# Order of the first input loads in a four-layer hybrid backbone: first w_in tile in two pieces, gate matrices behind x

### What does this kernel compute?

```python
sh1, sc1, g1, sh2, sc2, g2 = ada_mod(cond, w_ada[l], b_ada[l])   # silu(cond) @ w + b
h = x * (1 + sc1) + sh1
proj = h @ w_in_ab[j]
xa, ga, ub, vb = jnp.split(proj, 4, axis=-1)
ya, h_f, h_b = lru_mixer(xa, ga, ...)   # conv width 4, gates, scan in both directions, times gelu(ga)
yb = sgu_mixer(ub, vb, ...)
mix = jnp.concatenate([ya, yb], axis=-1) @ w_out_ab[j]
x = layer_norm(ALPHA * x + g1 * mix, ...)
# then the squared-ReLU MLP; odd layers mix by a 2-D DFT instead
```

### What does the change do?

The weights of the first two w_in tiles are laid out on the host by channel group (four pieces of 1024 columns, each 8 x 128) in both even layers. In the first layer the first piece of the first tile is loaded alone, as step `ldp`; the first channel group's projection waits for this piece only. The gate matrices now wait in GpSimd's queue for all of x of unit 0, and the other three pieces of the tile (`ldr`) and the second tile follow them. The load of x of unit 1, which waits for the whole first tile, so waits for `ldr`.

```diff
     def start_tiles():
-        first = [o.load("w_in_ab", 0, 0)]
+        t0 = o.ring()
+        o.step("ldp", t0, ("w_in_ab", 0, 0))
         o.step("gw", 0, 0)
-        t = o.ring()
-        o.step("ldx", t, ("w_in_ab", 0, 1))
-        first.append(t)
-        return first
+        o.step("ldr", t0, ("w_in_ab", 0, 0))
+        return [t0, o.load("w_in_ab", 0, 1)]
...
+    def piece(tile, c4):
+
+        return RING[:, tile.slot, c4 * 1024:(c4 + 1) * 1024].rearrange("p (k n) -> p k n", k=8)
...
             elif k == "xa":
                 l, c4, b, t, bk = a
                 q.bank(bk)
-                q.wait_ge("ld", t.uid)
-                from_h(banks[bk[0]][:], slot(t, 8), slice(c4 * 128, (c4 + 1) * 128), b, h_before(l)).then_inc(*q.mark("group_full", "xa", l, c4, b))
+                q.wait_ge(*(("ldp", t.uid) if l == 0 and b < 2 and c4 == 0 else ("ld", t.uid)))
+                from_h(banks[bk[0]][:], piece(t, c4), slice(0, 128), b, h_before(l)).then_inc(*q.mark("group_full", "xa", l, c4, b))
...
-            elif k == "ldx":
-                for kc in range(KC):
-                    q.wait_ge("x_in", kc, 0)
-                load(*a)
+            elif k == "ldp":
+                t, src = a
+                if t.before:
+                    q.wait_ge(*t.before)
+                q.run(e.dma_start(out=RING[:, t.slot, 0:1024], in_=weights[src[0]][src[1]][src[2]][:, 0:1024])).then_inc(*q.mark("ring_first", "ldp", t.uid, by=16))
+            elif k == "ldr":
+                t, src = a
+                q.run(e.dma_start(out=RING[:, t.slot, 1024:4096], in_=weights[src[0]][src[1]][src[2]][:, 1024:4096])).then_inc(*q.mark("ring%d" % t.slot, "ld", t.uid, by=16))
             elif k == "gw":
                 l, u = a
                 if l:
                     q.wait_ge(*hid_read(l - 1, u))
+                elif u == 0:
+                    for kc in range(KC):
+                        q.wait_ge("x_in", kc, 0)
...
+def _grouped(t):
+
+    t = t.copy()
+    first = t[:, 0:2].reshape(2, 2, 128, 8, 4, 128).transpose(0, 1, 2, 4, 3, 5)
+    t[:, 0:2] = first.reshape(2, 2, 128, 4096)
+    return t
```

More of the change, by code:

```diff
@@ L704 @@
     "rows_act", "rows_dve", "vnorm", "yb", "hid_sq", "hid", "four_y", "four_f", "fold",
-    "in_params", "in_cf", "in_cs", "in_gates0", "in_gates1", "in_bias", "in_chunk_b", "in_chunk_w", "in_pd1a", "in_pd1b", "in_pd2", "in_wf",
+    "ring_first", "in_params", "in_cf", "in_cs", "in_gates0", "in_gates1", "in_bias", "in_chunk_b", "in_chunk_w", "in_pd1a", "in_pd1b", "in_pd2", "in_wf",
     "in_row0", "in_row1", "in_row2", "y_out", "s_out",
@@ L914, in tensor_program @@
                 q.wait_ge("ld", t.uid)
-                from_h(banks[bk[0]][:], slot(t, 8), slice(c4 * 128, (c4 + 1) * 128), b, h_before(l)).then_inc(*q.mark("group_full", "ga", l, c4, b))
+                from_h(banks[bk[0]][:], piece(t, c4), slice(0, 128), b, h_before(l)).then_inc(*q.mark("group_full", "ga", l, c4, b))
             elif k == "gr":
@@ L1685 @@
     shared = {
-        "w_ada": _tiles(w_ada, 512), "w_in_ab": _tiles(w_in_ab, 512), "lru_w": _heads(lru_wa, lru_wx),
+        "w_ada": _tiles(w_ada, 512), "w_in_ab": _grouped(_tiles(w_in_ab, 512)), "lru_w": _heads(lru_wa, lru_wx),
         "sgu_ln_b": np.ascontiguousarray(sgu_ln_b, f32),
```

### Where does the old version spend its time?

One profiled execution on the slowest core, in us unless ns is written; L12 is line 12 of the kernel. 1 busy time (PEld: TensorE's weight loads), 2 busy tenths in 40 slices (PEclk: granted clock), 3 DMA queues, 4 the chain that ended last, 5 costly groups with the idle time before them and its releaser, 6 DMA issues.

```text
span 2215.4 us, 26710 instructions; the slowest of 8 cores (2184.8 to 2215.4 us)
## 1 busy us (share of the span) xinstructions
PE 1999.9 (90%) x11280; PEld 964.7 (44%) x11280; DVE 1121.0 (51%) x1725; ACT 841.6 (38%) x1304; POOL 201.5 (9%) x257
## 2 busy tenths in 40 slices
PE   1679799899999999999887879989999898999997
PEld 0234344344454544444433434434444454444446
DVE  0686675541237465322687667555123556542226
ACT  1673673320025453310376457433001445332014
POOL 0002001100000310000011110010000022000000
PEclk9879889899998999999998998999999898999998
DMA  9782367375653047693543325936547302332212
GB/s 196 136 143 46 60 112 135 59 131 87 105 152 81 1 80 111 105 146 55 86 76 56 61 48 95 152 59 126 93 86 190 76 6 38 58 58 50 46 29 106
DMA packets 31887, 195.88 MB, mean 88 GB/s; under 512 B 3580, under 2 KB 6164, under 8 KB 11032
## 3 DMA queue, kind: packets, MB, share of 16 engines
q0 software_dynamic: 23040, 163.85, 43.9%
q1 hardware_dynamic: 8728, 30.33, 4.0%
HBM read 351.64 MB, written 6.34 MB: 162 GB/s over the span
## 4 chain that ended last, share of the span: by engine, by line
PE 75%; DVE 12%; DMA 5%; ACT 5%; issue 2%; SPq 0%; POOL 0%; another core or an unknown queue 0%; ACTq 0%; DVEq 0%
PE pb L885 74%; DVE XS L1219 5%; DMA XS<-xin 2%; ACT BIG L1062 2%; DVE BIG L1227 2%; DMA RING<-w_ada 2%; DVE XS L1227 1%; DVE BIG L1350 1%; PE pb L1026 1%; ACT HB L1062 1%; DVE BIG L1219 1%; ACT BIG L1065 1%; DVE BIG L1224 1%; DMA BIG<-lru_w 1%; ACT L1062 1%
## 5 line engine op out<-in xcount | busy, mean ns | idle before, releaser
L885 PE MATMUL pb<-HB,RING 128*128 128x512 bf16 x3648 | 870.2, 398 | 65.3 <-ACT HB L1062 39.7
L885 PE MATMUL pb<-BIG,RING 128*128 128x512 bf16 (+1 forms) x3968 | 864.2, 375 | 11.4 <-ACT BIG L1065 7.8
L885 PEld LDWEIGHTS pb<-HB,RING 128*128 128x128 bf16 x3648 | 366.3, 101 | 538.1 <-issue 120.0
L885 PEld LDWEIGHTS pb<-BIG,RING 128*128 128x128 bf16 x3968 | 383.6, 99 | 433.3 <-issue 11.0
L1227 DVE SCALAR_TENSOR_TENSOR BIG<-pb,BIG 128x512 bf16<-128x512 f32 x384 | 264.0, 691 | 345.5 <-ACT BIG L1062 344.9
L1227 DVE SCALAR_TENSOR_TENSOR XS<-pb,MOD,XS 128x512 f32<-128x512 f32 (+1 forms) x196 | 144.2, 739 | 543.9 <-PE pb L885 543.7
L1062 ACT ACTIVATE BIG<-pb 128x512 bf16<-128x512 f32 (+1 forms) x432 | 254.8, 596 | 422.0 <-PE pb L885 405.1
L1062 ACT ACTIVATE HB<-XS 128x512 bf16<-128x512 f32 (+1 forms) x196 | 121.8, 622 | 697.7 <-DVE XS L1227 684.9
L1219 DVE TENSOR_TENSOR XS<-XS,pb 128x1024 f32<-128x1024 f32 (+1 forms) x200 | 231.7, 1173 | 12.8 <-PE pb L1026 10.0
L1062 ACT ACTIVATE HB<-XS,B2T,G2T 128x512 bf16<-128x512 f32 x168 | 127.1, 804 | 67.8 <-DVE XS L1219 67.8
L885 PE MATMUL pb<-BIG 128*128 128x512 bf16 (+4 forms) x472 | 113.7, 373 | 35.4 <-ACT BIG L1062 16.6
(11 more groups left out here) (77 smaller groups left out, 888.4 us busy)
## 6 DMA issues: line engine op xcount, KB each, us to landing
RING<-ffn_w POOLq DMA_DIRECT2D x82, 1024.0 KB, 9.7
RING<-w_ada POOLq DMA_DIRECT2D x48, 1024.0 KB, 13.3
RING<-w_in_ab POOLq DMA_DIRECT2D x16, 1024.0 KB, 10.2
RING<-w_out_ab POOLq DMA_DIRECT2D x8, 1024.0 KB, 10.9
BIG<-pd SPq DMA_DIRECT2D x4, 2048.0 KB, 17.5
BIG<-w_out_c SPq DMA_DIRECT2D x4, 2048.0 KB, 8.4
XS<-xin SPq DMA_DIRECT2D x8, 512.0 KB, 46.4
yout<-XS SPq DMA_DIRECT2D x8, 512.0 KB, 2.8
```

The source lines that it names most:

```text
L885: return q.run(e.matmul(out, lhsT=lhsT, rhs=rhs, start=start, stop=stop, **kw))
```

### How long did it take before?

| what | value |
|---|---|
| median of three runs | 2213.11 us |
| the profiled execution, its own time | 2216.98 us |
| its span (slowest core, core 0) | 2215.4 us |
| spans of the eight cores | 2184.8 to 2215.4 us |
| TensorE busy | 1999.9 us, 90% of the span |
| VectorE, ScalarE, GpSimd busy | 1121.0, 841.6, 201.5 us |
| chain that ended last | PE 75%, DVE 12%, DMA 5%, ACT 5%, issue 2% |
| granted TensorE clock, core 0 | 0.941 |

### What happened to the run time?

New time over old: 0.9957, so close to no change.

| | before | after |
|---|---|---|
| median | 2212.02 us (15 runs) | 2197.91 us (15 runs) |
| ratio, with its 95% interval | | 0.9957 (0.994 to 0.9975) |
| the profiled execution, its own time | 2216.98 us | 2208.06 us |
| its span | 2215.4 us (core 0) | 2206.5 us (core 2), 2198.4 us on core 0 |
| granted TensorE clock, core 0 | 0.941 | 0.943 |

The change makes the kernel faster by 0.43%, which is 9.5 us of 2212 (5.5 to 13.3 us by the interval). The two medians are 14.1 us apart, which is too much: the 15 times of the changed kernel lie in two groups, 8 at 2194.5 to 2197.9 us and 7 at 2202.4 to 2208.1 us, and the median is the last of the lower group.

What follows compares the result with a forecast made beforehand. The first 60 us were taken as load-bound, TensorE from about 138 us. x about 9 us earlier, mostly lost waiting for w_ada tile six, leaves about 2.5 us: 2210.5 us, range 2203 to 2217.

Steps and rivals of the forecast that it cites:

- the landing time of w_ada tile six: First layer's start: 11.0 MB behind x from 49.7 us take 37 to 39 us, so tile six lands at 86.5 to 89 us.
- x earlier by about 9 us: Start of the kernel: 2.6 MB fewer ahead of x, so x is complete near 49.5 us instead of 58.16 us.
- The first piece: First quarter of the first w_in tile: should land about 2 us after the last w_ada tile (39.32 us), not at 48.00 us.
- The price of 281 GB/s: Load rate from one 2.10 MB tile taking 7.45 us; makes the 2.6 MB removed ahead of x worth about 9 us.
- A later tile takes part of it back: Before the first scan: VectorE waits for w_ada tile six, so about 2.5 of 9 us survive.
- the 281 to 299 taken: Rate in GB/s at which the 11.0 MB behind x were expected to be read, giving 37 to 39 us.
- The shift is passed on to the end: After the first scan: later loads move with their releases; from about 138 us TensorE is the bound and passes the shift on.
- The forecast's own figure for a tile six that comes in time for the whole shift: Kernel time if w_ada tile six did not hold back the first scan: 2204 us.

### Why was the prediction wrong?

The step that failed is the landing time of w_ada tile six, the last load that VectorE waits for before the first scan (it adds the tile's result to MOD first). It was forecast at 86.5 to 89 us and came at 83.61 us, mainly because the 2.1 MB of x of unit 1, a load on another queue, were charged ahead of it in full, where 1.15 MB had moved.

In what follows, x is the input of unit 0, and the scan is the first scan of the recurrent mixer. The main cause of the measured gain is that 2.62 MB (three quarters of the first w_in tile, and the gate matrices) no longer stand ahead of the x of unit 0: its last block is taken up 8.8 us earlier (57.1 to 48.3 us, mean of the cores), the first scan starts 5.9 us earlier, and the kernel ends 9.5 us earlier (5.5 to 13.3). With the 1.57 MB of the tile put back ahead of x, x came 4.9 us later and the gain at the end shrank from 7.3 to 3.3 us; with the 1.05 MB of gate matrices put back, x came 3.2 us later. With the new weight layout alone the kernel took 0.9997 of before (0.9976 to 1.0018).

**x earlier by about 9 us: right.** The forecast had x complete near 49.5 us, worked out from one tile's 7.45 us; on core 0 its last block was taken up at 48.45 us. The first piece served its first matmul 4.1 us after the last w_ada tile (42.66 against 38.56 us), where 2 us were forecast, which cost nothing, as x came later still. The price of 281 GB/s was that of a tile loaded while the DMA engines were 0.82 busy; at x, 2.62 MB less were worth 8.8 us, or 298 GB/s.

**A later tile takes part of it back: right.** Before, the scan starts 33.6 us after x; in the changed kernel it is 36.5 us, and 35.6 us in a second measurement. With the second w_in tile loaded behind w_ada tile six, tile six was in at 75.7 us and the scan stood at 33.6 us again. With x of unit 1 held back until tile six was used it stood at 33.8 us.

**The landing of that tile: the step that failed.** The forecast had 11.0 MB moved behind x in 37 to 39 us from 49.7 us, so tile six at 86.5 to 89 us, so 2.5 of 9 us left. On core 0 it was multiplied at 83.61 us, 4.1 us before the middle of that, and the scan moved by 6.73 us, 4.2 us more than forecast. The terms of the 4.1 us:

- The queue started at 48.71 us, 1.0 us before the forecast.
- The 2.1 MB of x of unit 1 were charged in full ahead of tile six. They were issued only at 62.63 us, when the first tile was whole, and 1.15 MB had moved when tile six was used. The other 0.95 MB are 3.3 us at the rate of the next point.
- What was read is 8.9 + 1.15 = 10.05 MB in 34.9 us, 288 GB/s, inside the 281 to 299 taken and just below their middle. This takes 0.2 us back.

That the rate came out right is in part luck, as it is the mean of two unlike stretches. In the mean of the cores of the changed kernel the DMA engines read 226 GB/s from 48 to 58 us, where it was 322 GB/s before the change, and 337 GB/s from 64 to 76 us (twice the bytes written by GpSimd's queue, plus those of SyncE's). The forecast had neither the slow start nor the higher rate.

The share of x of unit 1 that did move costs about its bytes. With it held back the cores read 336 GB/s from 64 to 76 us, as much with one queue as with two. Tile six then came 31.0 us after the start of the queue, against 33.7 and 34.6 us in the two measurements of the changed kernel: 2.6 to 3.6 us for the 1.04 to 1.20 MB that had moved, which at 337 GB/s are 3.1 to 3.6 us.

The Trainium skill, "HBM Reference", Specifications (TRN2), says that two cores share one HBM domain and that each gets about 358 GB/s when both stream. Here all eight cores load at once, and from 64 to 76 us they read 316 to 348 GB/s each, a little below that share. Over 3 us the record has more: from 96 to 99 us of the kernel with x of unit 1 held back, core 0 moved 360 GB/s while its neighbour, core 1, wrote 193 GB/s of weights that are read in twice the bytes, so the split need not be even.

**The shift is passed on to the end: right, within what was measured.** The four first scans of the groups keep their distances, and over six measurements of five kernels with the new start the scan is earlier by 6.8 us in the mean and the end by 7.6 us. The mean span of the eight cores scatters less than the slowest core, and it follows the scan: shorter by 8.5, 5.9, 4.1, 9.5 and 8.5 us where the scan is earlier by 7.1, 5.9, 4.2, 8.4 and 9.3 us (the changed kernel measured again; gates ahead of x; rest of the tile ahead of x; x of unit 1 late; ga tile late), and 0.3 us longer where it is 0.2 us later (layout alone). The main comparison by itself has 3.6 us more at the end than at the scan, which its interval allows; in the second measurement of the same kernel it is 7.3 (2.6 to 11.9) against 7.1 us. That removing the wait for tile six moves the end further is not shown: with the second w_in tile behind it the scan came 2.2 us earlier than in the second measurement, but the mean core span gained no more (8.5 us), and the ratio, 0.9962, is between the two of the changed kernel. The granted clock gave no part there: 0.955 for both kernels on the chip of the second measurement. In the two profiles of the first chip the mean core span is 5.7 us shorter (2198.7 to 2193.0 us). Where the 3.6 us of the first measurement come from, if they are more than scatter, is open.

**The range.** 2203 to 2217 us stood on a gain of 2.5 us and on a median of before of three runs; faster by over 0.3%, which is what came, had a chance of 0.2. The forecast's own figure for a tile six that comes in time for the whole shift, 2204 us, is 9 us below before; with the wait still in place, and 5.9 us at the scan, the kernel gained as much. Of these 9.5 us the corrected landing explains the 5.9; the rest is the open 3.6 us, so a right landing time alone would have given about 2206 us, still inside the range.

### What carries over to other kernels?

At the start of a load-bound kernel, sort the first loads by when their first reader can start, and cut a tile whose first reader needs a quarter of it: here 2.62 MB taken from ahead of the first input were worth 8.8 us at that input. Then look for the next load in the same queue on which the engines wait in order, since it may arrive no sooner than before; here the wait for it cost 2 to 3 of these 8.8 us. When charging bytes to that load, count only those that are issued and moved before it, and not the whole of a transfer that overlaps it; here those that did move before it cost about their full time, although they were on another queue.

### What did the runs show of the hardware?

Two neighbouring cores (0 and 1, 2 and 3, 4 and 5, 6 and 7) need not get the same share of a load-bound stretch, and their shares add up to one total. In the kernel before, from 52 to 76 us, they read 312 and 342, 304 and 347, 339 and 320, 313 and 345 GB/s: sums of 650 to 659. Paired otherwise (0 with 3, 2 with 5, 4 with 7, 6 with 1) the same cores sum to 624 to 683.

In the second measurement of the changed kernel, tile six was multiplied at 84.2 and 78.2 us on cores 0 and 1, at 83.5 and 80.1 on 2 and 3, at 84.9 and 80.5 on 4 and 5, at 78.1 and 85.8 on 6 and 7, and with the same program and the same bytes the median spans of cores 1, 3, 5 and 7 over 12 executions were 2177.9 to 2181.1 us against 2184.6 to 2189.4 us for 0, 2, 4 and 6. The kernel before shows no such order on that chip: its eight medians are 2190.0 to 2194.7 us. In the profile of the second measurement the neighbour with tile six first has the shorter span in all four pairs, by 7.1 to 11.9 us. Cores 0 and 1 of that profile, timeline of 60 to 90 us, first core 0:

```profile
84.22 1.01 PE L890 MATMUL pb<-SCB,RING 128*128 128x2 bf16 x32 [6.53 <-DMA RING<-w_ada]
...
85.27 0.17 DVE L1224 TENSOR_TENSOR MOD<-pb,PT 128x8 f32<-128x8 f32 x1 [3.91 <-PE pb L890]
...
85.81 2.35 DVE L1355 TENSOR_TENSOR_SCAN BIG<-BIG,PT 128x1024 f32<-128x1024 f32 x1
```

and core 1, where the update of MOD doesn't wait:

```profile
78.20 1.01 PE L890 MATMUL pb<-SCB,RING 128*128 128x2 bf16 x32 [6.19 <-DMA RING<-w_ada]
...
79.25 0.17 DVE L1224 TENSOR_TENSOR MOD<-pb,PT 128x8 f32<-128x8 f32 x1
...
79.79 2.35 DVE L1355 TENSOR_TENSOR_SCAN BIG<-BIG,PT 128x1024 f32<-128x1024 f32 x1
```

The pattern is not fixed: in the profile of the first chip cores 0 and 1 had tile six at 83.6 and 83.2 us. The metric is the slowest core, so what one neighbour gains in such a stretch doesn't count.
